# An eight-core encoder layer on Trainium2: no barrier between jobs, other places for output tiles and banks, later transposes, and moved loads

**Trace summary.** How to read it: one execution, slowest core, us unless ns; L and a number is a source line. 1 busy time by engine, 2 the same in 40 slices (tenths; PEclk the granted TensorE clock), 3 DMA queues, 4 the chain that set the end, 5 groups by cost and what they waited for, 6 DMA issues and landing times.

```text
span 1791.1 us, 33454 instructions; the slowest of 8 cores (1757.2 to 1791.1 us)
## 1 busy us (share of the span) xinstructions
PE 1471.4 (82%) x12048; PEld 766.5 (43%) x12048; DVE 987.6 (55%) x1333; ACT 905.5 (51%) x1438; POOL 104.8 (6%) x149
## 2 busy tenths in 40 slices
PE   1678999888878756998988987884789999898898
PEld 0334434355555323443435556432334344454553
DVE  3666342366677836634237667683664520576766
ACT  3453452376586425255236658552554523466664
POOL 1000131000000000013000000000000310000000
PEclk9989999898969978999989986897899999899989
DMA  9331724343576762173524466767325225255537
GB/s 206 99 98 31 141 76 110 58 95 85 114 210 208 227 127 84 36 136 80 124 41 109 89 134 195 219 219 135 99 77 107 63 71 122 41 116 113 127 119 271
DMA packets 213088, 215.37 MB, mean 120 GB/s; under 512 B 100288, under 2 KB 186304, under 8 KB 212160
## 3 DMA queue, kind: packets, MB, share of 16 engines
q1 hardware_dynamic: 174144, 173.61, 33.5%
q0 software_dynamic: 37488, 34.91, 13.7%
q10 hardware_dynamic: 1296, 4.72, 0.9%
HBM read 188.22 MB, written 44.04 MB: 130 GB/s over the span
## 4 chain that ended last, share of the span: by engine, by line
PE 53%; DVE 15%; DMA 11%; ACT 7%; issue 7%; SPq 4%; POOL 1%; POOLq 1%; DVEq 0%; ACTq 0%
PE psall L670 28%; PE psall L705 5%; PE psall L744 4%; DMA y<-s_AR 4%; DMA s_AR<-s_AR 4%; SPq L450 3%; PE psall L729 2%; PE psall L690 2%; DVE s_AR L1447 2%; DVE s_AR L1218 2%; PE psall L664 2%; DMA s_AR<-xw 2%; ACT s_AR L1037 2%; POOL s_AR L621 1%; PE psall L885 1%
## 5 line engine op out<-in xcount | busy, mean ns | idle before, releaser
L670 PE MATMUL psall<-s_hT,s_wblk 128*128 128x512 bf16 (+1 forms) x2320 | 529.2, 378 | 10.1 <-DVE s_CH L1352 10.1
L1182 ACT ACTIVATE s_AR<-psall 128x1024 bf16<-128x1024 f32 (+1 forms) x288 | 272.5, 952 | 157.0 <-PE psall L818 83.1
L670 PEld LDWEIGHTS psall<-s_hT,s_wblk 128*128 128x128 bf16 x2320 | 207.8, 100 | 251.4 <-issue 35.6
L1410 DVE TENSOR_TENSOR s_AR<-s_AR,s_cb 128x1024 bf16<-128x1024 bf16 (+1 forms) x288 | 182.2, 644 | 89.4 <-ACT s_AR L1182 87.5
L664 PE MATMUL psall<-s_cb,s_AR 128*128 128x128 bf16 x640 | 63.7, 261 | 125.3 <-DVE s_AR L1218 113.4
L744 PE MATMUL psall<-s_wblk,s_hT 128*128 128x512 bf16 x640 | 152.8, 388 | 0.0
L1218 DVE SCALAR_TENSOR_TENSOR s_AR<-s_AR,s_small 128x1024 bf16<-128x1024 f32 x80 | 100.9, 1283 | 80.6 <-ACT s_small L1029 40.7
L670 PE MATMUL psall<-s_hT,s_AR 128*128 128x512 bf16 (+1 forms) x432 | 98.0, 387 | 50.7 <-POOLq L565 49.4
L1295 DVE CAST s_AR<-psall 128x512 bf16<-128x512 f32 x48 | 33.2, 691 | 149.1 <-PE psall L670 148.2
L664 PEld LDWEIGHTS psall<-s_cb,s_AR 128*128 128x128 bf16 x640 | 50.4, 117 | 141.4 <-issue 139.9
L690 PE MATMUL psall<-s_wblk,s_catA 128*128 128x512 bf16 x384 | 101.1, 387 | 10.1 <-DVE s_AR L1447 10.1
(11 more groups left out here) (113 smaller groups left out, 2209.2 us busy)
## 6 DMA issues: line engine op xcount, KB each, us to landing
s_AR<-xw SPq DMA_DIRECT2D x119, 512.0 KB, 4.7
y<-s_AR SPq DMA_DIRECT2D x48, 512.0 KB, 3.9
s_AR<-vscr SPq DMA_DIRECT2D x60, 384.0 KB, 5.5
vscr<-s_AR SPq DMA_DIRECT2D x96, 192.0 KB, 2.2
s_AR<-vscr SPq DMA_DIRECT2D x24, 480.0 KB, 7.0
s_AR<-s_AR SPq DMA_DIRECT2D x192, 32.5 KB, 2.2
s_catA<-wpw POOLq DMA_DIRECT2D x12, 512.0 KB, 11.3
s_wblk<-wkq POOLq DMA_DIRECT2D x12, 512.0 KB, 6.9
```

The costliest lines, as they stand in the source:

```text
L670: ins = e.matmul(ps, lhsT=w[:, kc, c0:c0 + 128], rhs=cols(kc), start=(kc == 0), stop=(kc == 7))
L1182: e.activation(out=P[N % 3][:, 0:2 * w].rearrange("p (h n) -> p h n", h=2), in_=PSALL[:, b0:b0 + 1024].rearrange("p (h n) -> p h n", h=2)[ ...
L1410: e.tensor_tensor(out=pt, in0=pt, in1=mask.unsqueeze(1).to_broadcast([128, n, w]), op=ALU.mult).then_inc(sem["dve_mask"], 1)
```

**Timings so far.**

| | before |
|---|---|
| median of 3 runs, us | 1800.09 |
| profiled execution, us | 1792.65 |
| its span on the slowest core (core 3), us | 1791.1 |
| spans of the 8 cores, us | 1757.2 to 1791.1 |
| mean granted clock of the cores | 0.916 to 0.929 |
| TensorE / VectorE / ScalarE / GpSimd busy | 82% / 55% / 51% / 6% |
| first projection stage of the three jobs | from 66.5, 643.7 and 1231.8 us |
| DMA moved | 215.37 MB, mean 120 GB/s |

**Task.**

```python
h = rms_norm(x, norm_pre)
q, k, v, g_attn, c_a, c_b, g_conv = split(h @ w_in)          # 1024 -> 3584 columns
q, k = rope_partial(q), rope_partial(k)                      # 8 heads of 64
attn = dilated_mixture_attention(q, k, v) * silu(g_attn)     # windows (128,1), (512,4), (2048,16)
u = depthwise_conv31(c_a * sigmoid(c_b)) + conv_b
conv = (silu(layer_norm(u)) @ w_pw + b_pw) * silu(g_conv)
y = x + rms_norm(concat(attn, conv) @ w_out, norm_post)
```

**Change tried.** Every `stage_end` and its semaphore is taken out. In its place each engine waits for the single work whose area or bank it overwrites: TensorE's first two units for the last two scaled output tiles, ScalarE's first sigmoid and VectorE's first band for the last output tiles, and so on. Three output areas move (`xt2s`, `ots`, `junk2s`), the projection units use other banks (`c1_bank`), and so do convolution and values (`conv_bank`). TensorE transposes a pair of later rows one unit later (`pair_at(job, un, 2)` for 1), and VectorE copies it one unit later. At the start of the kernel three of the four weight loads wait for normalised rows. In attention four value loads are issued at other steps, and the weights of the next head pairs also wait for a step of the current one.

Not shown: the same `stage_end` taken out of the other four programs, and `PB[s % 4]`, `PB[n % 4]` and `PB[bs + j]` replaced by `conv_bank` and `c1_bank` in ScalarE's and VectorE's programs.

```diff
-        xt2s = [area(6144 + 1024 * i, 1024) for i in range(4)]
-        ots = [area(10240 + 1024 * i, 1024) for i in range(2)]
-        junk2s = [area(12288 + 512 * i, 1024, BF16) for i in range(2)]
+        xt2s = [area((6144, 7168, 11424, 8192)[i], 1024) for i in range(4)]
+        ots = [area(9376 + 1024 * i, 1024) for i in range(2)]
+        junk2s = [area((5632, 21056)[i], 1024, BF16) for i in range(2)]
...
-            "pool_set", "stage",
+            "pool_set",
...
 
+        def c1_bank(un, part):
+            return PB[(3 * (un % 2) + part + 2) % 6]
+
+        def conv_bank(s):
+            return PB[(s + 2) % 4]
+
...
         def sync_program(e):
-            def stage_end(k):
-                e.drain().then_inc(sem["stage"], 1)
-                e.wait_ge(sem["stage"], 5 * k)
-
...
                 if job > 0:
-                    e.wait_ge(sem["ld_val"], m.at("ld_val", job - 1))
+                    e.wait_ge(sem["pool_ones"], m.at("pool_ones", (job - 1, len(v_tiles(job - 1)) - 1)))
                 e.dma_start(out=val[:], in_=vald[job]).then_inc(sem["ld_val"], 16)
                 m.put("ld_val", job, 16)
-                k += 1
-                stage_end(k)
                 n0, rest = len(first_tiles(job)), a_order(job)[1]
+                e.wait_ge(sem["dve_rope"], m.at("dve_rope", ("tab", job)))
                 for i in range(2):
                     load_x(job, rest[i], n0 + i)
                 units = c1_units()
                         load_gain(job + 1)
                         for i in range(1, 3):
                             load_x(job + 1, tiles[i], i)
-                    if 0 < hp < 4 and n == 0:
-                        load_far_mid(job, hp, 1)
                     for bt in range(3):
                         for to in range(1, 4):
                             if N == NSTEP * (to - 1) + fill_plan(job, to - 1)[1][bt] + TURN + 2:
...
                     for bt in range(3):
                         if hp < 3 and n == fill_plan(job, hp)[1][bt] + 1:
                             rope_gather(job, hp + 1, bt)
-                    if hp < 3 and n == 9:
+                    if 0 < hp < 4 and n == 4:
+                        load_far_mid(job, hp, 1)
+                    if hp < 3 and n == 6:
                         load_near_last(job, hp + 1)
-                    if hp < 3 and n == 16:
+                    if hp < 3 and n == 11:
                         load_far_mid(job, hp + 1, 0)
-                    if hp < 3 and n == 20:
+                    if hp < 3 and n == 22:
                         load_near_first(job, hp + 1)
                 for i in range(3, min(EARLY + 3, len(tiles))):
...
-            for w in range(4):
+            load_w(0, 0)
+            for w in range(1, 4):
+                e.wait_ge(sem["dve_norm"], m.at("dve_norm", ("hb", 0, (6, 9, 11)[w - 1])))
                 load_w(0, w)
-            k = 0
             for job in range(NJOB):
-                if job > 0:
-                    for i in range(2):
-                        e.wait_ge(sem["st_y%d" % i], m.at("st_y%d" % i, (job - 1, NTE - 2 + i)))
-                k += 1
-                stage_end(k)
                 zb = zero_blocks(job)
                 e.wait_ge(sem["pe_c1"], m.at("pe_c1", ("ab", job, 19)))
                 load_w(job, 4)
...
                 e.wait_ge(sem["pe_proj"], m.at("pe_proj", ("kq", job, 0, len(kq_chunks(job)) - 1)))
+                e.wait_ge(sem["pe_pv"], m.at("pe_pv", (job, 0, 5, 1)))
                 load_w(job, 8)
                 for hp in range(3):
                     e.wait_ge(sem["pe_proj"], m.at("pe_proj", ("kq", job, hp + 1, len(kq_chunks(job)) - 1)))
+                    e.wait_ge(sem["pe_pv"], m.at("pe_pv", (job, hp + 1, 5, 1)))
                     load_w(job, 9 + hp)
...
                     e.wait_ge(sem["dve_c2"], m.at("dve_c2", ("co", job, s - 4)))
-                if s in (0, 3):
+                if s in (0, 2):
                     e.wait_ge(sem["dve_c1"], m.at("dve_c1", (job, 18 if s == 0 else 19)))
                 if s % 4 == 0:
                     g = s // 4
                     e.wait_ge(sem["ld_u%d" % g], m.at("ld_u%d" % g, (job, 1, g)))
                     e.wait_ge(sem["dve_band"], m.at("dve_band", (job, s + 3)))
                 for k in range(9):
-                    ins = e.matmul(PB[s % 4], lhsT=band[s][:, k, :], rhs=u4[:, s, k:k + QL], start=(k == 0), stop=(k == 8))
+                    ins = e.matmul(conv_bank(s), lhsT=band[s][:, k, :], rhs=u4[:, s, k:k + QL], start=(k == 0), stop=(k == 8))
                 ins.then_inc(sem["pe_conv"], 1)
...
                 transpose_rows(0, n)
-            k = 0
             for job in range(NJOB):
-                k += 1
-                stage_end(k)
                 if zero_blocks(job):
                     e.wait_ge(sem["pool_set"], m.at("pool_set", ("hT", job)))
                 for un, g, i in c1_units():
-                    bs = 3 * (un % 2)
+                    if un == 0:
+                        e.wait_ge(sem["dve_hT"], m.at("dve_hT", (job, len(first_tiles(job)) - 1)))
+                    if job > 0 and un < 2:
+                        e.wait_ge(sem["dve_out"], m.at("dve_out", ("scaled", job - 1, NTE - 2 + un)))
                     wa, wb, wc = [c1_weights(g, part) for part in range(3)]
                     if i == 0:
                         ld = ("ld_wg", "ld_w1", "ld_w0", "ld_wx")[g]
                         e.wait_ge(sem[ld], m.at(ld, (job, g)))
                     if un >= 2:
                         e.wait_ge(sem["dve_c1"], m.at("dve_c1", (job, un - 2)))
+                    if g == 0 and i in (2, 3):
+                        e.wait_ge(sem["dve_hT"], m.at("dve_hT", (job, len(first_tiles(job)) + 4 * i - 5)))
                     if i < 4:
                         def cols(kc):
                             return hT[:, kc, i, Q0:Q0 + QL]
-                        project(PB[bs], wa, 0, cols)
-                        project(PB[bs + 1], wb, 0, cols).then_inc(sem["pe_c1"], 1)
+                        project(c1_bank(un, 0), wa, 0, cols)
+                        project(c1_bank(un, 1), wb, 0, cols).then_inc(sem["pe_c1"], 1)
                         m.put("pe_c1", ("ab", job, un))
-                        project(PB[bs + 2], wc, 0, cols).then_inc(sem["pe_c1"], 1)
+                        project(c1_bank(un, 2), wc, 0, cols).then_inc(sem["pe_c1"], 1)
                         m.put("pe_c1", ("g", job, un))
                     else:
                         def cols(kc):
                             return halo(hT[:, kc])
-                        a, b = [PB[bs + j][:, 0:32].rearrange("p (r s n) -> p r s n", r=4, s=2) for j in range(2)]
+                        a, b = [c1_bank(un, j)[:, 0:32].rearrange("p (r s n) -> p r s n", r=4, s=2) for j in range(2)]
                         project(a, wa, 0, cols)
                         project(b, wb, 0, cols).then_inc(sem["pe_c1"], 1)
                         m.put("pe_c1", ("ab", job, un))
-                    n = pair_at(job, un, 1)
+                    n = pair_at(job, un, 2)
                     if n is not None:
                         for j in range(n, n + 2):
...
                 norm_rows(0, n)
                 if n == 4:
                     rope_sines(0)
-            k = 0
             for job in range(NJOB):
-                k += 1
-                stage_end(k)
                 for un, g, i in c1_units():
-                    bs = 3 * (un % 2)
+                    if job > 0 and un == 0:
+                        e.wait_ge(sem["dve_out"], m.at("dve_out", ("ot", job - 1, NTE - 2)))
...
-            k = 0
             for job in range(NJOB):
-                k += 1
-                stage_end(k)
                 if job == 0:
                     e.wait_ge(sem["ld_cb"], m.at("ld_cb", "cb"))
+                else:
+                    e.wait_ge(sem["pe_out"], m.at("pe_out", (job - 1, NTE - 1, 1)))
+                    e.wait_ge(sem["dve_out"], m.at("dve_out", ("ot", job - 1, NTE - 1)))
                 for un, g, i in c1_units():
-                    bs = 3 * (un % 2)
+                    if job > 0 and (g, i) == (3, 0):
+                        for o in range(2):
+                            e.wait_ge(sem["st_y%d" % o], m.at("st_y%d" % o, (job - 1, NTE - 2 + o)))
                     if i < 4:
```

More of the change, by code:

```diff
@@ L743, in project_values @@
                 for kc in range(8):
-                    ins = e.matmul(PB[n % 4], lhsT=hT[:, kc, r, 128 * b:128 * b + 128], rhs=wblk[0][:, kc, :],
+                    ins = e.matmul(conv_bank(n), lhsT=hT[:, kc, r, 128 * b:128 * b + 128], rhs=wblk[0][:, kc, :],
                                    start=(kc == 0), stop=(kc == 7), skip_group_check=True)
@@ L1074, in evict_values @@
                 dst = Vs[n % 3].rearrange("p k (x c) -> p k x c", x=3)[:, :, 0:3:2, :]
-                e.activation(out=dst, in_=PB[n % 4].rearrange("p (k x c) -> p k x c", k=4, x=2), func=AF.Copy).then_inc(sem["act_v"], 1)
```

(19 more changed lines are left out.)

**Estimate beforehand.** The prediction took TensorE, busy 82% of the span, to bound the kernel. Its terms, 42 + 48 + 12 + 6 = 108 us, were cut to 100 for colliding transfers, giving 1700 us, range 1676 to 1738.

**Outcome.** Run time went down by 6.3%.

| | before | after |
|---|---|---|
| median of 4 runs, us | 1797.78 (1790.56 to 1800.84) | 1685.54 (1680.71 to 1753.61) |
| ratio, 95% interval | | 0.9372 [0.9327, 0.9417] |
| profiled execution, us; its slowest core's span | 1792.65; 1791.1 | 1687.71; 1686.1 |
| spans of the 8 cores, us | 1757.2 to 1791.1 | 1661.2 to 1686.1 |
| mean granted clock of the cores | 0.916 to 0.929 | 0.941 to 0.950 |

The kernel is 112 us faster, inside the range given. Some runs fall into a slower state, in which cores show a lower granted clock; such runs (one of the four after, 1753.61 us) are left out of the ratios and of the experiments' times, and without it the changed kernel's median is 1683.37 us.

A forecast was written before the change was run, and what follows sets the result against it.

The forecast's parts named there:

- The turns: Two turns between jobs: without the barrier's 24.4 us hold on TensorE, 21 us saved a turn, 42 in all.
- 3 us a turn back for weights that would land late: Turns: next group's 1.5 MB of weights takes some 8 to 15 us, against about 11 until the fourth unit; 3 us deducted.
- the second-last output tile scaled before TensorE needs it: Turns: the first unit needs only this tile, scaled by 617.8 us, before TensorE is done.
- the store and the drain of GpSimd's queue: Turns, before the change: the barrier waits for the last store, 7.59 us, and GpSimd's queue drain, 10.41 us.
- The projection stages: Three projection stages: one unit more distance covers TensorE's waits for normalised rows and the clock recovers; 16 us a job, 48.
- The start: Kernel start: transfers saturated to 45 us; holding back three of four weight loads begins the first unit about 12 us earlier.
- Attention: Attention: moved loads ease TensorE's waits for rotated keys' transfers, 24.6 us, and the key copy, 19.2; perhaps 6 us gained.
- 8 were taken off for transfers that would collide: Whole kernel: some of the 108 us sum lost to transfers that now collide, leaving 100.
- The way to a slower end: Late weights for units 3, 6, 9; nine head-pair starts delayed 8 us each; with 30 us at turns, 1802 us; slower 0.02.

**Why the prediction was right, and where a term missed.**

The main cause: the change took idle time from TensorE, which bounds the kernel, in two kinds of place of like size. At the two turns between jobs it stood 24.2 and 23.5 us and now stands 2.6 and 3.1, 42.1 us together; in the three projection stages it waited for normalised rows, and those stages are 43.8 us shorter. Attention gave 13.2 us. Undone one at a time, the kernel took 1719.6 us with the barrier put back at the turns, 1740.4 with the transposes put back one unit earlier, and 1708.5 with the loads of attention put back, against 1683.4 for the change (1685.5 in the median of all its runs) and 1797.8 before. The three losses, 36, 57 and 25 us, come to 118 where the whole change gave 114, so little is left for the moved areas and banks, which were not tried by themselves.

**The turns, forecast 42 us, measured 42.1.** The price was read rightly from the barrier's 24.4 us. The reason for the rest was not, and that the sum fits is luck: the forecast took 3 us a turn back for weights that would land late, and had the second-last output tile scaled before TensorE needs it. In the projection stages of the second and third job none of TensorE's waits ends with a weight load. The 2.6 us left at the first turn are a wait of 2.5 us for that very tile, which itself came behind a store of 5.71 us. After it VectorE comes to the first units straight from the last output tile, and that shows in the stage behind: 108.2 us without the barrier and 104.1 with it in job 2, 108.3 and 106.6 in job 3. So 4.1 and 1.7 us of the gain at the turns came back as VectorE's lateness.

**What made the barrier dear.** The forecast named the store and the drain of GpSimd's queue one after the other. With the barrier put back for four engines and GpSimd left out, the turns took 8.7 and 8.8 us, against 25.3 and 24.4 with it. GpSimd had just issued five weight loads for the next job, and its drain ended 0.7 to 0.8 us after the last of them landed, at both turns on all eight cores, before and with the barrier put back (642.55 and 643.32 us at the first turn before). The store had landed 5.0 us or more ahead of that end in each case, so it was the loads and not the store that held the barrier.

**The projection stages, forecast 16 us a job, measured 15.6, 11.4 and 16.8.** The mechanism, a pair of transposes of normalised rows that comes one unit too soon and waits behind the short halo unit, is shown by undoing it: with the transposes one unit earlier 15.8, 17.7 and 21.1 us come back. About two thirds of the gain in the first job is waiting and a third is the clock: TensorE's busy time for the same work fell from 100.6 to 95.6 us as the mean granted clock rose from 0.91 to 0.97. The forecast said about 103 us for the stage: it took 103.8 in the first job, but 108.2 and 108.3 in the others, of which 4.1 and 1.7 us are VectorE's lateness after the turn. The halo unit still costs one wait of 4.2 to 4.4 us a job, now for VectorE's copy of the pair before.

**The start, forecast 12 us, measured 0.7 us worse.** This step failed. It said that transfers, saturated up to 45 us, set the start, so three held-back weight loads would bring the first unit forward by 12 us. The DMA share from 20 to 45 us did fall, from 1.17 to 0.36, and row loads fell from 43.5% to 31.1% of the chain of the first 69 us; yet the first projection matmul still came at 68.0 us (67.3 before). With all weights loaded at once again it came at 67.2. What paces the start is VectorE, which in program order makes the rotation tables between the rows and waits for ScalarE's sines there; moved behind the rows, they let projection begin at 56.6 us. Besides, the held-back loads now meet the last row load: 6.1 to 8.6 us on the eight cores, where it took 4.0 to 5.0 before and 4.2 to 5.5 with all weights loaded at once. And even the early start was worth nothing, 1684.6 us: the table work, now in front of VectorE's first units, made the stage 112.5 us long instead of 103.8. A high DMA share is not a wait for DMA; the chain of the start had VectorE's and ScalarE's table lines in it.

**Attention, forecast 6 us, measured 13.2 by the medians of the cores.** The mechanism was right and the size too small: the near scores' wait for the copy of rotated keys went from 19.2 us in six waits to 0.8. With the loads at their old places, six value loads just ahead, the transfers of 32 KB of rotated keys ahead of that copy took 6.4 us at the second head pair before and 6.6 with the loads put back, and 1.8 in the changed kernel. With the loads put back attention takes 14.4 us more.

**The sum.** The terms made 108 us and 8 were taken off for transfers that would collide; the time fell by 112. Measured by the medians of the cores the four terms make 98: the 108 without the 12 us of the start and 4 of the projection stages, but with 7 more from attention. That this lies so near the forecast's 100 is luck, as the 8 us taken off stood for no wait that was named. The rest of the 112 lies in the slowest core, which stands 14 us above the median after and 17 before in the profiled executions, and in the spread of runs; it was not resolved further. The way to a slower end, nine head-pair starts delayed by the loads moved forward, did not occur: TensorE's waits for the rotated keys' transfers stayed at 24.7 us (24.6 before), and those for the near-key copy all but went.

**What to carry to other kernels.**

A barrier is as dear as its slowest member. Here that was GpSimd, whose drain outlasted the loads it had just issued for the next stage: leave such a member out first, then replace the rest by waits for what is overwritten. When a step of TensorE waits for a chain through two other engines, count the distance in time and not in units: one short unit in between undoes it. Before pricing relief of the DMA queues, see in the chain whether a transfer or an engine's own order of work ends last there, and whether the engine that comes free early only finds its work moved behind the next wait.

**What the runs showed of the hardware.**

A drain on GpSimd lasted until its own outstanding loads had landed: in 32 turns (two turns, eight cores, the kernel before and the one with the barrier put back) it took 5.0 to 12.3 us and ended 0.7 to 0.8 us after the landing of the last load. SyncE's drain did not do that: it took 0.09 to 0.14 us, in the same turns and in those of the barrier of four engines, while a load of 16 KB that it had just issued landed 5.8 to 8.8 us after the drain's end. The Trainium skill's page "DMA: Bandwidth & Descriptors" (SWDGE vs HWDGE vs iDMA) has GpSimd's own cores compute the descriptors of its DMAs, which fits a queue that is busy beyond the issue; the issue itself took 0.87 us each here, and how much of the drain is descriptor work and how much landing no run here tells apart.

Small transfers suffer beside large ones that the same engine issues: four transfers of 32 KB of rotated keys on SyncE landed 6.4 and 6.6 us after issue in the two kernels that issue six value loads, up to 480 KB each, just ahead of them, and after 1.8 us in the kernel that issues none there.
